# Moving all of a gate's weights behind the expert gathers in a decoder block on eight cores

### What is the reference?

```python
mod = silu(c) @ w_ada + b_ada                       # c: (1, 1024), w_ada: (1024, 6144)
sh_m, sc_m, gt_m, sh_f, sc_f, gt_f = split(mod, 6)
h = rmsnorm(x, norm_mix_g) * (1 + sc_m) + sh_m      # x: (1, 256, 1024)
x = x + gt_m * (mixer(h @ w_in) @ w_out)            # sparse attention and retention
h = rmsnorm(x, norm_ffn_g) * (1 + sc_f) + sh_f
# PEER: 8 heads x 16 experts for each token, chosen by w_pq and sub_keys
u, v = u_emb[eid], v_emb[eid]                       # eid: (256, 8, 16) of 16384 experts
ffn = sum(gate * gelu(u . h) * v)
x = x + gt_f * ffn                                  # gt_f: the gate of this change
out = rmsnorm(x, norm_final_g)
```

### What does the change do?

The gate's first four blocks of 128 rows leave the stream and come behind the gathers on GpSimd's queue as two transfers of 1 MB, `gate_pairs`. The last four follow as before. The stream has 48 units, so every gather uses a ring position two earlier than before. TensorE opens the gate's accumulation with its bias and takes all eight blocks behind the last gather; none is taken between the last two gathers any more.

```diff
-          ("pq", 1), ("gate", GT_F))
+          ("pq", 1))
...
-TAIL_K = KC // 2
+PAIRS = 2
+TAIL_K = 2 * PAIRS
...
         def tail_block(k):
-            at = k - TAIL_K
-            return unit(TAIL + at // 2)[:, D * (at % 2):D * (at % 2) + D]
+            return unit(TAIL + k // 2)[:, D * (k % 2):D * (k % 2) + D]
...
+            for i in range(PAIRS):
+                pool.wait_ge(*used(TAIL + i - RING))
+                pool.dma_start(unit(TAIL + i)[:], gate_pairs[i, :, 0:UNIT]).then_inc(pair_loaded[i], 16)
             for k in range(TAIL_K, KC - 1):
                 if k % 2 == 0:
-                    pool.wait_ge(*used(TAIL + (k - TAIL_K) // 2 - RING))
+                    pool.wait_ge(*used(TAIL + k // 2 - RING))
                 pool.dma_start(tail_block(k), gate_whole[k - TAIL_K]).then_inc(tail_loaded[k - TAIL_K], 16)
...
             def open_gate():
 
-                for k in range(TAIL_K):
-                    n = FIRST_UNIT["gate", GT_F] + k // 2
-                    if k % 2 == 0:
-                        loaded(n)
-                    for dq in range(G):
-                        first = D * (k % 2) + DQ * dq
-                        last = gate_product(k, dq, unit(n)[:, first:first + DQ], start=(k == 0), stop=False)
-                    if k % 2:
-                        last.then_inc(units_used, 1)
                 for dq in range(G):
                     e.matmul(ps[quarter(dq), MOD[GT_F], 0:DQ],
-                             ident[:, G * GT_F + dq:G * GT_F + dq + 1].to_broadcast([P, TO]), rows[:], start=False,
+                             ident[:, G * GT_F + dq:G * GT_F + dq + 1].to_broadcast([P, TO]), rows[:], start=True,
                              stop=False)
 
             def gate_block(k):
 
-                e.wait_ge(tail_loaded[k - TAIL_K], 16)
+                if k < TAIL_K:
+                    e.wait_ge(pair_loaded[k // 2], 16)
+                else:
+                    e.wait_ge(tail_loaded[k - TAIL_K], 16)
...
             for j in range(N_GATHERS):
                 n = N_UNITS + j
-                if j == N_GATHERS - 1:
-                    gate_block(TAIL_K)
                 gather_landed(e, j)
...
-            for k in range(TAIL_K + 1, KC):
+            for k in range(KC):
                 last = gate_block(k)
```

More of the change, by code:

```diff
@@ L55 @@
           ("in", "kr"), ("modT", SC_F), ("in", "qr"), ("in", "vr"), ("modT", SH_F), ("in", "gr"), ("out", 0), ("pq", 0),
-          ("pq", 1), ("gate", GT_F))
-UNITS_OF = {"mod": 4, "modT": 4, "in": 2, "out": 4, "pq": 4, "gate": 2}
+          ("pq", 1))
+UNITS_OF = {"mod": 4, "modT": 4, "in": 2, "out": 4, "pq": 4}
 FIRST_UNIT = {}
@@ L88, with build @@
 KIWI = ATT_D + ATT_H
-def build(nc, own_in, xT, stream, gate_whole, gate_halves, keys_in, rows_in, cols_in, kiwi_in, tables, experts, out):
+def build(nc, own_in, xT, stream, gate_pairs, gate_whole, gate_halves, keys_in, rows_in, cols_in, kiwi_in, tables, experts, out):
     with ExitStack() as ctx:
@@ L233, in build @@
         tail_loaded = [sem(f"tail_loaded{k}") for k in range(TAIL_K, KC)]
+        pair_loaded = [sem(f"pair_loaded{i}") for i in range(PAIRS)]
         last_loaded = sem("last_loaded")
@@ L1100 @@
     w_gate = w_ada[0][:, GT_F * D:GT_F * D + D]
-    source["gate", GT_F] = units(w_gate[0:TAIL_K * P], 2)
     source["out", 0] = units(w_out[0], 2)
@@ L1115 @@
         "stream": pitched(np.concatenate([source[part] for part in STREAM])),
+        "gate_pairs": pitched(units(w_gate[0:TAIL_K * P], 2)),
         "gate_whole": w_gate[TAIL_K * P:(KC - 1) * P].reshape(-1, P, D),
@@ L1133 @@
     nc = bacc.Bacc("TRN2", target_bir_lowering=False, num_devices=1)
-    names = ("own_in", "xT", "stream", "gate_whole", "gate_halves", "keys_in", "rows_in", "cols_in", "kiwi_in", "tables", "experts")
+    names = ("own_in", "xT", "stream", "gate_pairs", "gate_whole", "gate_halves", "keys_in", "rows_in", "cols_in", "kiwi_in", "tables", "experts")
     args = [nc.dram_tensor(n, maps[0][n].shape, F32, kind="ExternalInput").ap() for n in names]
```

### What did one profiled run look like?

One profiled execution on the slowest core, in us unless ns is written; L12 is line 12 of the kernel. 1 busy time (PEld: TensorE's weight loads), 2 busy tenths in 40 slices (PEclk: granted clock), 3 DMA queues, 4 the chain that ended last, 5 costly groups with the idle time before them and its releaser, 6 DMA issues.

```text
span 282.6 us, 3592 instructions; the slowest of 8 cores (280.5 to 282.6 us)
## 1 busy us (share of the span) xinstructions
PE 170.9 (60%) x1423; PEld 80.7 (29%) x1423; DVE 136.6 (48%) x354; ACT 38.1 (13%) x93; POOL 40.2 (14%) x47
## 2 busy tenths in 40 slices
PE   2893596997699999996367522417433343343353
PEld 2651164444343446554143101201000000000021
DVE  4023023059980698925020940899455445445532
ACT  2430040000100401024012001221000000000020
POOL 3000000000000000000000474207535234000000
PEclk9999577899689999999959655755555555555557
DMA  6999999999999999999999999999999999999960
GB/s 146 318 332 351 334 337 346 329 355 343 344 335 325 313 339 354 336 340 336 342 340 349 339 349 343 300 341 347 339 341 343 334 344 339 347 332 355 329 228 19
DMA packets 13424, 91.22 MB, mean 323 GB/s; under 512 B 1664, under 2 KB 2064, under 8 KB 2656
## 3 DMA queue, kind: packets, MB, share of 16 engines
q1 hardware_dynamic: 7632, 52.70, 54.7%
q0 software_dynamic: 5344, 36.00, 37.6%
q10 hardware_dynamic: 432, 2.29, 3.1%
HBM read 90.86 MB, written 0.13 MB: 322 GB/s over the span
## 4 chain that ended last, share of the span: by engine, by line
DMA 72%; PE 8%; another core or an unknown queue 7%; DVE 5%; issue 3%; POOL 2%; ACT 1%; SPq 1%; DVEq 0%
DMA ring<-stream 47%; DMA ring<-experts,eid 25%; POOL ring L319 2%; PE ps L1047 1%; PE ps L768 1%; PE ps L810 1%; PE ps L828 1%; DVE shared L715 1%; ACT shared L335 1%; PE ps L873 1%; PE ps L757 1%; SPq L297 1%; PE ps L1032 1%; PE ps L1019 0%
## 5 line engine op out<-in xcount | busy, mean ns | idle before, releaser
L1047 PE MATMUL ps<-ring,lhs 128*32 128x256 f32 x256 | 34.6, 631 | 59.9 <-DVE lhs L706 58.2
L319 POOL DMA_INDIRECT ring<-experts,eid x32 | 34.7, 1086 | 195.8 <-DVE eid L667 155.8
L820 PE MATMUL ps<-ring,h 128*128 128x512 f32 x128 | 60.1, 627 | 0.0
L715 DVE CUSTOM_DVE_ANT_0 shared<-ring,shared 128x1024 f32<-128x1024 f32 x32 | 39.2, 1226 | 39.4 <-DMA ring<-experts,eid 39.3
L820 PEld LDWEIGHTS ps<-ring,h 128*128 128x128 f32 x128 | 25.3, 202 | 31.0 <-issue 31.0
L1047 PEld LDWEIGHTS ps<-ring,lhs 128*32 128x32 f32 x256 | 7.6, 141 | 86.3 <-issue 86.3
L516 DVE CUSTOM_DVE_ANT_0 ring<-ring,c_row 128x1024 f32<-128x1024 f32 x24 | 27.7, 1222 | 0.0
L335 ACT ACTIVATE shared<-ps 128x512 f32<-128x512 f32 (+1 forms) x16 | 7.8, 516 | 72.0 <-PE ps L828 25.6
L432 ACT ACTIVATE gelus<-dots 128x1 f32<-128x1 f32 x32 | 6.5, 203 | 80.1 <-DVE dots L715 77.9
L757 PE MATMUL ps<-ring,c_col 128*32 128x256 f32 x128 | 10.9, 477 | 7.8 <-DMA ring<-stream 7.8
L1019 PE MATMUL ps<-ring,hfT 128*32 128x256 f32 x128 | 10.6, 471 | 5.2 <-DMA ring<-stream 5.2
(11 more groups left out here) (205 smaller groups left out, 167.1 us busy)
## 6 DMA issues: line engine op xcount, KB each, us to landing
ring<-stream SPq DMA_DIRECT2D x50, 1024.0 KB, 12.5
ring<-gate_whole POOLq DMA_DIRECT2D x3, 512.0 KB, 35.8
h<-xT ACTq DMA_DIRECT2D x1, 1152.0 KB, 8.6
h<-keys_in ACTq DMA_DIRECT2D x1, 1024.0 KB, 11.9
ring<-experts,eid POOLq DMA_INDIRECT x32, 34.3
ring<-gate_halves POOLq DMA_DIRECT2D x2, 256.0 KB, 35.9
kiwi<-kiwi_in POOLq DMA_DIRECT2D x1, 288.0 KB, 10.7
tab<-tables SPq DMA_DIRECT2D x1, 192.0 KB, 10.1
```

The source lines that it names most:

```text
L319: pool.indirect_dma_start(out=unit(n)[:], out_offset=None, in_=experts, in_offset=bass.IndirectOffsetOnAxis(ap=eid[:, j:j + 1], axis=0)).t ...
L715: e.tensor_tensor_reduce(u_prod, unit(n)[:, 0:D], h_spread, 1.0, 0.0, ALU.mult, ALU.add, dots[:, j:j + 1]).then_inc(dot_ready, 1)
L820: last = e.matmul(ps[:, banks[c], :], h[:, k, P * c:P * c + P], block_w, start=(k == 0), stop=(k == KC - 1))
L1047: last = e.matmul(ps[quarter(dq), EXPERTS, 0:DQ], lhs[j % LHS_RING][:], unit(n)[:, first:first + DQ], start=(j == 0), stop=(j == N_GATHERS ...
```

### What were the times without the change?

| | |
|---|---|
| median of 3 runs | 285.12 us (284.2 to 285.36) |
| profiled execution, its own time | 284.69 us |
| span of its slowest core (core 1) | 282.6 us (all cores 280.5 to 282.6) |
| PE busy | 170.9 us (60%) |
| DVE busy | 136.6 us (48%) |
| POOL busy | 40.2 us (14%) |
| DMA | 91.22 MB, mean 323 GB/s |
| share of the chain that ended last | DMA 72%, of it stream 47% and gathers 25% |

### What happened to the run time?

Run time went up by 0.6%.

The changed kernel took 286.64 us, median of 13 runs, against 284.54 us of the kernel before in as many. The ratio is 1.006, with a 95% interval of 1.0032 to 1.0088: a small loss. The ratio compares undisturbed runs only, so four runs after, of 290.8 to 293.0 us, are not in it; the 13 before lay between 283.6 and 286.1 us.

The account below looks back on a forecast made before the run. The prediction took the DMA engines to bound the kernel from start to end, so only the move's two edges counted: 285.1 - 0.9 (end) + 0.6 (hand-over) = 284.8 us, range 283.2 to 286.8 us.

Parts of the forecast that it names:

- a gain of 0.9 us at the end: After the last gather: TensorE keeps up with landing gate blocks, only four matmuls (0.5 us) follow; gain 0.8, perhaps 1.2 us.
- a loss of 0.6 us at the hand-over: From stream to gathers, near 164 us: queues empty for 0 to 2 us unless first packets move up; 0.6 us lost.
- The DMA engines bound the kernel, and no byte is saved.: Start to end: engines busy in tenths of 9 and more in nearly every slice; the change moves no byte fewer.
- The strongest way to the other side: Slower case: full 2 us hole at the hand-over, no end gain because a straggling DMA engine lands tail blocks late; 287 us.
- Once 14 gathers are out, no second hole comes.: At the second sixteen gathers: their indices are ready late, but fourteen gathers are already out, so no hole there.

### Why was the prediction wrong?

The forecast was 284.8 us and no change that matters, from a gain of 0.9 us at the end and a loss of 0.6 us at the hand-over. The kernel became 0.6% slower (1.0032 to 1.0088), 286.64 us in the middle.

**The main cause is the hole at the hand-over from the stream to the gathers.** With the gate's 2 MB out of the stream, the DMA engines of several cores ran dry before the first gather's data came. On the slowest core the rate fell to 217 and then 49 GB/s in the two stretches of 2 us from 160 us, where the kernel before had moved 320 and 365 GB/s; from 155 to 170 us 975 KB were missing, 2.9 us at 340 GB/s, and that core's span grew by 2.8 us. With the first gather made to wait longer, the changed kernel rose to 1.018 of before, and the old one, under the same edit, stayed at 0.999. With four gathers issued ahead of the experts' names, so that nothing ran dry, the changed kernel was at 1.0005 (0.9986 to 1.0024), and the old one with the same four at 0.9988; these two ran on another chip, where the changed kernel was not timed without them. With only two issued ahead the changed one stayed at 1.004 and the old one came to 0.997, so how much of the loss such gathers bring back is less sure than that a later one adds to it.

Point by point:

- *The DMA engines bound the kernel, and no byte is saved.* Right: 91.22 MB in both, and the rate is near 340 GB/s outside the hole.
- *The hand-over can leave the queues empty for 0 to 2 us, unless the gathers' first packets move up; 0.6 us lost.* The mechanism was right, and this is the first of two terms that were mis-sized: it measured 2.9 us on the slowest core and 1.2 us in the mean of the eight. The 0.6 us was taken from core 1, whose first gather before was issued at 159.12 us. Other cores issued theirs as late as 160.80 us even in that execution, and the time goes by the slowest. The first packets did move up, from 3.7 to 4.8 us behind the issue to 1.5 to 3.0 us. That was not enough: on the slowest core a gather issued at 160.61 us, into queues that ran dry from 162 us, had brought 0.06 MB by 164 us, and the full rate came only 2.7 to 4.3 us behind the issue.
- *The strongest way to the other side was a full 2 us hole and nothing gained at the end, 287 us.* The size is nearly what came: this names a loss of 1.9 us, and 2.1 us were measured. It gave a straggling DMA engine as the reason at the end, and no run here shows that.
- *Once 14 gathers are out, no second hole comes.* Right: from 175 to 270 us all cores keep a share of 0.98 to 1.00.
- *0.9 us gained at the end (worked out as 0.8, perhaps 1.2), since only four matmuls of 0.5 us together follow the last landing.* Wrong, and the second term that was mis-sized: it measured nothing. On the slowest core VectorE went on 1.5 us after the last half block had landed before, and 1.35 us after; over all eight cores the mean was 1.0 us before and 1.1 us after. The 0.5 us was 4/24 of a row of matmuls that overlap: before, on core 1, the 24 of them took 2.81 us together and 634 ns each. By themselves the four took longer: 0.63 us on core 4 at a granted clock of 1.00, and 1.2 us from their weight load to VectorE's start on the slowest core at 0.50. With the hole closed in both kernels, the changed one was not seen to be the faster (1.0005 against 0.9988).

```profile
274.08 0.63 PE L772 MATMUL ps<-ring,c_col 128*32 128x256 f32 x4 [0.17 <-DMA ring<-gate_halves]
```

The cores of a pair suggest why the slowest core lost more than the mean; this is read from the traces, and no run tested it. While core 3 moved 49 GB/s, core 2 moved 414 GB/s, against 348 GB/s in the same window before; core 2 then ended at 280.4 us, earlier than before, and core 3 at 284.5 us. Cores 6 and 7 show the same: 98 GB/s beside 389 in that window, against 352 and 344 before. So it looks as if the neighbour at once used part of what a core left, and as if it came back only at the end: from 272 to 275 us core 3 moved 392 GB/s and core 2 145. A metric that takes the slowest core gets the hole and not what the neighbour made of it.

The first packets are only part of the wait. The gather's instruction lasts 1.02 us, and the first packets moved 1.5 to 3.0 us after it began. The hole was set by what comes later, the 2.7 to 4.3 us to the full rate.

### What carries over to other kernels?

When work is moved away from a place where two producers of transfers hand over, look at what covers the gap there. It must last from the end of the first one's queue to the second one's issue plus the measured time to its full rate, here 2.7 to 4.3 us, and on the core where that issue comes last. In this kernel independent bytes were worth something ahead of the data-dependent transfers, and behind them nothing that could be measured, since the last landing ends the kernel. If an experiment must issue something early, tie it to a landing and not to the use by an engine that may be behind: TensorE was done with unit 44 at 155.6 us on one core and at 163.5 us on another, and tied to its landing the first gather was issued at 155.0 to 156.7 us on all eight.

### What was not expected of the hardware?

- The wait for the experts' names varies from core to core and from run to run. In the execution with 1 MB kept in the stream, the slowest core, core 2, had its first gather at 164.63 us, against 158.02 us on core 0. The mean granted clock from 100 to 158 us was 0.79 on core 2 and 0.90 on core 0. The clock alone does not set it: core 2 of the kernel before had 0.79 there too, and its first gather at 159.67 us. What moves it was not tried.
- With 2 MB queued behind the last query unit, this spread hardly shows in the time: with first gathers from 161.72 to 166.27 us the kernel before stayed at 0.999. Without it the spread becomes time nearly one to one: 4.8 us later and 5.2 us longer in the mean of the eight cores. In the 12 runs with four early gathers the changed kernel stayed within 284.72 to 285.65 us.
- The busy share of the DMA engines did not tell their rate. Core 2 of the kernel after shows 1.01 at 414 GB/s (162 to 164 us), core 3 of the kernel before 1.01 at 320 GB/s (160 to 162 us), and core 1 of the kernel after 1.00 at 259 GB/s (164 to 170 us).
